# Duplicate experts decided once for all units from 16 claim groups, with a spread built by per-token bf16 matmuls

**Trace summary.** The page is one execution under the profiler, slowest core; times in us unless marked ns, Lnnn a source line. Parts: engine busy times, 40 slices in busy tenths (PEclk is TensorE's granted clock), DMA queues, the critical chain, the costliest instruction groups (busy, mean ns, idle before and its releaser), DMA issues.

```text
span 726.2 us, 6515 instructions; the slowest of 8 cores (719.0 to 726.2 us)
## 1 busy us (share of the span) xinstructions
PE 508.2 (70%) x2508; PEld 220.0 (30%) x2508; DVE 376.3 (52%) x752; ACT 85.1 (12%) x267; POOL 206.0 (28%) x135
## 2 busy tenths in 40 slices
PE   3899998998666766597913036323396788999984
PEld 0122323343111212255603034121241434544321
DVE  0500597411000100239889999999995856484002
ACT  0000012542000010011010013300141010100000
POOL 0000000000000000004483546855687652335600
PEclk9999999999999999898865556555597679989998
DMA  8999999999999999999999999999999999969994
GB/s 259 343 340 345 334 340 342 342 341 331 345 339 337 346 339 342 342 329 344 340 343 335 333 340 341 337 344 324 344 331 337 338 345 329 325 237 301 338 344 171
DMA packets 35221, 238.89 MB, mean 329 GB/s; under 512 B 5497, under 2 KB 5753, under 8 KB 6301
## 3 DMA queue, kind: packets, MB, share of 16 engines
q0 software_dynamic: 18432, 122.38, 49.7%
q1 hardware_dynamic: 16758, 116.09, 47.0%
HBM read 249.78 MB, written 0.52 MB: 345 GB/s over the span
## 4 chain that ended last, share of the span: by engine, by line
DMA 35%; DVE 32%; PE 25%; issue 4%; POOL 2%; ACT 1%; SPq 1%; DVEq 0%; POOLq 0%
DMA ring<-weights 25%; DVE ring L1338 13%; PE sc L758 7%; DMA ring<-exp_v,expert_v 6%; PE z L419 5%; DMA ring<-exp_u,expert 4%; DVE prod L1051 2%; DVE uc L1052 2%; PE yps L714 2%; DVE hot_a L1217 2%; PE z L702 2%; DVE claims L1223 2%; PE tr L687 2%; POOL ring L389 1%; PE z L469 1%
## 5 line engine op out<-in xcount | busy, mean ns | idle before, releaser
L385 POOL DMA_INDIRECT ring<-exp_u,expert x64 | 118.2, 1847 | 288.2 <-DVE expert L1206 208.0
L1338 DVE SCALAR_TENSOR_TENSOR ring<-ring,x 128x2048 f32<-128x2048 f32 x64 | 144.0, 2287 | 15.4 <-DMA ring<-exp_u,expert 15.2
L758 PE MATMUL sc<-ring,spread 128*64 128x512 f32 x512 | 126.1, 639 | 15.9 <-DMA ring<-exp_v,expert_v 15.9
L389 POOL DMA_INDIRECT ring<-exp_v,expert_v x64 | 86.3, 1348 | 76.4 <-PE sc L758 56.7
L419 PE MATMUL z<-ring,xT 128*64 128x512 f32 x384 | 90.3, 601 | 19.0 <-DMA ring<-weights 19.0
L758 PEld LDWEIGHTS sc<-ring,spread 128*64 128x64 f32 x512 | 36.0, 145 | 92.8 <-issue 65.7
L673 PE MATMUL sc<-claims,hot_a 128*128 128x128 f32 x128 | 22.5, 358 | 53.0 <-DVE claims L1223 53.0
L419 PEld LDWEIGHTS z<-ring,xT 128*64 128x64 f32 x384 | 24.7, 136 | 70.7 <-issue 37.5
L702 PE MATMUL z<-table,hot_at 128*128 128x256 f32 x128 | 39.5, 450 | 8.7 <-ACT z L909 8.7
L419 PE MATMUL z<-ring,mT 128*64 128x512 f32 x128 | 31.0, 604 | 16.1 <-DMA ring<-weights 15.4
L714 PE MATMUL yps<-posts,hot_a 128*128 128x64 f32 x128 | 23.2, 366 | 24.7 <-DVE posts L1310 24.7
(11 more groups left out here) (256 smaller groups left out, 552.4 us busy)
## 6 DMA issues: line engine op xcount, KB each, us to landing
ring<-weights SPq DMA_DIRECT2D x108, 1024.0 KB, 33.3
xT<-x_t SPq DMA_DIRECT2D x1, 1152.0 KB, 11.5
ring<-exp_u,expert POOLq DMA_INDIRECT x64, 23.3
ring<-exp_v,expert_v POOLq DMA_INDIRECT x64, 16.8
out<-y SPq DMA_DIRECT2D x2, 256.0 KB, 2.0
xT<-x_t SPq DMA_DIRECT2D x1, 384.0 KB, 3.8
par<-params SPq DMA_DIRECT2D x1, 272.0 KB, 13.7
con<-consts SPq DMA_DIRECT2D x1, 172.0 KB
```

The source lines that it names most:

```text
L385: pool.indirect_dma_start(ring[n % RING][:, :], None, exp_u, bass.IndirectOffsetOnAxis(ap=expert[:, unit, k:k + 1], axis=0)).then_inc(gath ...
L389: pool.indirect_dma_start(ring[n % RING][:, :], None, exp_v, bass.IndirectOffsetOnAxis(ap=expert_v[:, unit, k:k + 1], axis=0), bounds_chec ...
L758: m = pe.matmul(sc[T * e:T * e + T, b, :], spread[:, unit, k, :], w[:, c:c + B], start=False, stop=last)
L1338: dve.scalar_tensor_tensor(out=row, in0=row, scalar=1.0, in1=x2[:].rearrange("p c f -> p (c f)"), op0=ALU.mult, op1=ALU.mult, accum_out=hi ...
```

**Timings so far.**

| | before |
|---|---|
| time, median of 3 runs | 727.68 us (726.80 to 729.14) |
| the profiled execution | 728.03 us, span 726.2 us |
| spans of the cores | 719.0 to 726.2 us |
| mean granted TensorE clock, the two dies | 0.857, 0.855 |
| PE, DVE, ACT, POOL busy | 508.2, 376.3, 85.1, 206.0 us |
| moved by DMA | 238.89 MB, mean 329 GB/s |
| chain that ended last | DMA 35%, DVE 32%, PE 25% |

**Task.**

```python
def _peer_chunk(xc, w_peer_q, sub_keys_1, sub_keys_2, expert_u, expert_v):
    C = xc.shape[0]
    q = (xc @ w_peer_q).reshape(C, PEER_HEADS, 2, HALF_KEY)      # 8 heads, 2048 wide x
    s1 = jnp.einsum('chd,nd->chn', q[:, :, 0], sub_keys_1)        # 128 keys on each side
    s2 = jnp.einsum('chd,nd->chn', q[:, :, 1], sub_keys_2)
    v1, i1 = lax.top_k(s1, TOPK)                                  # TOPK = 16
    v2, i2 = lax.top_k(s2, TOPK)
    cand = (v1[..., :, None] + v2[..., None, :]).reshape(C, PEER_HEADS, TOPK * TOPK)
    cidx = (i1[..., :, None] * N_KEYS + i2[..., None, :]).reshape(C, PEER_HEADS, TOPK * TOPK)
    best, pos = lax.top_k(cand, TOPK)
    eidx = jnp.take_along_axis(cidx, pos, axis=-1).reshape(C, PEER_HEADS * TOPK)
    g = jax.nn.softmax(best, axis=-1).reshape(C, PEER_HEADS * TOPK)
    h = jnp.einsum('cd,ced->ce', xc, expert_u[eidx])              # 16384 experts, 8 KB a row
    a = jax.nn.gelu(h, approximate=False) * g
    return jnp.einsum('ce,ced->cd', a, expert_v[eidx])

for l in range(DEPTH):                                            # DEPTH = 1
    mix = _mixer(x, ...)       # input projection, causal convolution and window attention, output projection
    x = _layer_norm(ALPHA * x + mix, ...)
    x = _layer_norm(ALPHA * x + _peer(x, ...), ...)
```

**Change tried.** A claim group is now four tiles of one unit: 16 groups, each with a matrix of its own (128 keys by 128 keys). A group in which an expert was claimed twice gives zero for it (`merge`), and the table is the largest name over all groups (`make_table`). Every unit's one-hot matrix is turned right behind its claim and kept in bf16; the table is kept as two bf16 parts. All 16 look-ups run in one row (`look_up(n)`, `cut(n)`, `sum_up(n)`), and one `decide` covers all 64 v tiles. Every pick then has an owner (itself, or the largest name), and the spread of two units at a time is built by matmuls per token: a one-hot of owner partitions (`hot_p`) times a one-hot of owner tiles that carries the coefficient in three bf16 parts (`make_posts`, `post`), 192 matmuls for each of two phases, copied out by ScalarE (`spread_out`). Phase 0 is made before the first v tile, phase 1 during those of unit 1. The diff, without its buffers and semaphores:

```diff
-HALVES = 2
-LOOKS = TOPK // 2
+CLASH = CLAIM + PICKS
+GROUPS = 4
+PER = TOPK // GROUPS
+PICKED = UNITS * TOPK
+PHASES = 2
+SPAN = PICKED // PHASES
+LOTS = 4
+LOT = T // LOTS
 ABSENT = 1 << 20
...
                 pe.wait_ge(first_ready, unit + 1)
                 pe.wait_ge(claims_ready, unit + 1)
+                if unit >= 2:
+                    pe.wait_ge(sums_out, unit - 1)
                 for k in range(TOPK):
-                    c = NKEY * (unit // 2)
-                    m = pe.matmul(sc[:, 0, c:c + NKEY], hot_a[:, k, :], claims[:, k, :], start=unit % 2 == 0 and k == 0,
-                                  stop=unit % 2 == 1 and k == TOPK - 1)
+                    c = NKEY * (k // PER)
+                    m = pe.matmul(sc[:, unit % 2, c:c + NKEY], hot_a[:, k, :], claims[:, k, :], start=k % PER == 0,
+                                  stop=k % PER == PER - 1)
                 m.then_inc(claimed, 1)
 
             def turn_first(unit):
 
-                pe.wait_ge(again_ready, unit + 1)
-                for group in range(4):
-                    n = 4 * unit + group
-                    if n < 2:
-                        pe.wait_ge(rq_t_ready, UNITS)
-                    else:
+                pe.wait_ge(rq_t_ready, min(unit + 2, UNITS))
+                for group in range(GROUPS):
+                    n = GROUPS * unit + group
+                    if n >= 2:
                         pe.wait_ge(first_t_ready, n - 1)
-                    for q in range(4):
-                        m = pe.transpose(tr[:, group % 2, P * q:P * q + P], hot_a[:, 4 * group + q, :], ident)
+                    for q in range(PER):
+                        m = pe.transpose(tr[:, group % 2, P * q:P * q + P], hot_a[:, PER * group + q, :], ident)
                     m.then_inc(first_turned, 1)
 
-            def look_up(unit, lo, hi):
-
+            def look_up(n):
+
+                if n < 2:
+                    pe.wait_ge(ln_set, 8)
+                else:
+                    pe.wait_ge(look_read, n - 1)
                 pe.wait_ge(table_ready, 1)
-                for group in range(lo, hi):
-                    n = LOOKS * unit + group
-                    if n < 2:
-                        pe.wait_ge(ln_set, 8)
-                    else:
-                        pe.wait_ge(look_read, n - 1)
-                    pe.wait_ge(first_t_ready, 4 * unit + group // 2 + 1)
-                    for q in range(2):
-                        c = HALVES * NKEY * q
-                        m = pe.matmul(z[:, group % 2, c:c + HALVES * NKEY], hot_at[:, 2 * group + q, :],
-                                      table[:, :, :].rearrange("p h b -> p (h b)"), start=True, stop=True)
-                    m.then_inc(looked, 1)
-
-            def post(unit):
-
-                pe.wait_ge(posts_ready, unit + 1)
-                if unit == 0:
-                    pe.wait_ge(keys_read, UNITS - 1)
+                pe.wait_ge(first_t_ready, n + 1)
+                for q in range(PER):
+                    for part in range(2):
+                        m = pe.matmul(z[:, n % 2, NKEY * q:NKEY * q + NKEY], hot_at[:, n // GROUPS, PER * (n % GROUPS) + q, :],
+                                      table[:, part, :], start=part == 0, stop=part == 1)
+                m.then_inc(looked, 1)
+
+            def turn_slots(dst, src, done):
+
+                for e in range(2):
+                    lo, hi = T * e, T * e + T
+                    m = pe.matmul(dst[lo:hi, :], src[lo:hi, :], con[lo:hi, K_IDENT + lo:K_IDENT + hi], start=True, stop=True)
+                m.then_inc(done, 1)
+
+            def turn_owners():
+
+                pe.wait_ge(owner_ready, 1)
+                pe.wait_ge(keys_read, UNITS)
+                turn_slots(yps[:, 0:T], owner[:, :], owner_turned)
+
+            def turn_coefs(phase):
+
+                pe.wait_ge(coef_ready, phase + 1)
+                pe.wait_ge(keys_read, UNITS)
+                turn_slots(misc[:, T * phase:T * phase + T], coef[:].rearrange("p u k -> p (u k)"), coef_turned)
+
+            def post(phase, lot):
+
+                n = LOTS * phase + lot
+                pe.wait_ge(posts_ready, phase + 1)
+                pe.wait_ge(hot_p_ready, lot // 2 + 1)
+                if n < 2:
+                    pe.wait_ge(look_read, UNITS * GROUPS)
                 else:
-                    pe.wait_ge(gates_ready, unit)
-                for k in range(TOPK):
-                    m = pe.matmul(yps[:, 0:UNITS * TOPK], hot_a[:, k, :], posts[:, k, :], start=k == 0, stop=k == TOPK - 1)
+                    pe.wait_ge(spread_ready, n - 1)
+                for i in range(LOT):
+                    t = LOT * lot + i
+                    for part in range(3):
+                        m = pe.matmul(z[:, n % 2, SPAN * i:SPAN * i + SPAN], hot_p[t // (T // 2)][:, t % (T // 2), :],
+                                      posts[part][:, :, t], start=part == 0, stop=part == 2)
                 m.then_inc(posted, 1)
 
...
+                    turn_first(unit - 1)
...
             for unit in range(UNITS - 2, UNITS):
                 claim_experts(unit)
-            turn_first(0)
-            look_up(0, 0, LOOKS)
-            post(0)
+                turn_first(unit)
+            for n in range(UNITS * GROUPS):
+                look_up(n)
+            turn_owners()
+            pe.wait_ge(sums_out, UNITS)
             for b in range(2):
                 pe.matmul(sc[:, b, :], alpha_i[:, :], x1[:, b, :], start=True, stop=False)
-            beside = {
-                (0, 0): lambda: turn_first(1), (0, 2): lambda: look_up(1, 0, 2), (0, 13): lambda: post(1),
-                (1, 0): lambda: turn_first(2), (1, 6): lambda: turn_first(3),
-                (1, 13): lambda: post(2), (2, 3): lambda: post(3),
-            }
-            for group in range(2, LOOKS):
-                beside[0, 2 + group] = lambda group=group: look_up(1, group, group + 1)
-            for pair in range(LOOKS // 2):
-                beside[1, 1 + pair] = lambda pair=pair: look_up(2, 2 * pair, 2 * pair + 2)
-                beside[1, 7 + pair] = lambda pair=pair: look_up(3, 2 * pair, 2 * pair + 2)
+            turn_coefs(0)
+            for lot in range(LOTS):
+                post(0, lot)
+            beside = {(1, 2): lambda: turn_coefs(1)}
+            for lot in range(LOTS):
+                beside[1, 6 + 2 * lot] = lambda lot=lot: post(1, lot)
             for unit in range(UNITS):
                 for k in range(TOPK):
                     if (unit, k) in beside:
                         beside[unit, k]()
                     w = slot(n_v(unit, k))
                     if k == 0:
-                        pe.wait_ge(spread_ready, unit + 1)
+                        pe.wait_ge(spread_ready, LOTS * (unit // (UNITS // PHASES) + 1))
...
+            def claims_out(unit):
+
+                act.wait_ge(claimed, unit + 1)
+                act.activation(claim_sums[unit][:, :], sc[:, unit % 2, :], ACT.Copy).then_inc(sums_out, 1)
+
             def first_out(unit):
 
-                for group in range(4):
-                    act.wait_ge(first_turned, 4 * unit + group + 1)
-                    if unit:
-                        act.wait_ge(looked, LOOKS * (unit - 1) + 2 * group + 2)
-                    act.activation(hot_at[:, 4 * group:4 * group + 4, :].rearrange("p k s -> p (k s)"), tr[:, group % 2, :],
-                                   ACT.Copy).then_inc(first_t_ready, 1)
-
-            def sum_up(unit):
-
-                for group in range(LOOKS):
-                    act.wait_ge(look_cut, LOOKS * unit + group + 1)
-                    for q in range(2):
-                        for half in range(HALVES):
-                            k, c = 2 * group + q, NKEY * (HALVES * q + half)
-                            m = act.activation(z[:, group % 2, c:c + NKEY], z[:, group % 2, c:c + NKEY], ACT.Copy,
-                                               accum_out=found[:, half, k:k + 1])
-                    m.then_inc(look_read, 1)
-
-            def table_out():
-
-                act.wait_ge(claimed, UNITS)
-                act.activation(table[:, :, :].rearrange("p h b -> p (h b)"), sc[:, 0, 0:HALVES * NKEY], ACT.Copy)\
-                    .then_inc(table_ready, 1)
+                claims_out(unit)
+                for group in range(GROUPS):
+                    act.wait_ge(first_turned, GROUPS * unit + group + 1)
+                    act.activation(hot_at[:, unit, PER * group:PER * group + PER, :].rearrange("p k s -> p (k s)"),
+                                   tr[:, group % 2, :], ACT.Copy).then_inc(first_t_ready, 1)
+
+            def sum_up(n):
+
+                act.wait_ge(look_cut, n + 1)
+                for q in range(PER):
+                    k, c = PER * n + q, NKEY * q
+                    m = act.activation(z[:, n % 2, c:c + NKEY], z[:, n % 2, c:c + NKEY], ACT.Copy, accum_out=found[:, k:k + 1])
+                m.then_inc(look_read, 1)
+
+            def spread_out(phase, lot):
+
```

(336 more changed lines are left out.)

25 lines of the change are left out of this document (14 added, 11 removed).

**Effect.** Slower: a run takes 0.73% more time than it did.

| | before | after |
|---|---|---|
| time, median of 4 runs | 727.51 us (726.80 to 729.14) | 733.94 us (733.29 to 734.48) |
| ratio after/before | | 1.0073, interval 1.0045 to 1.0100 |
| the profiled execution, span | 726.2 us | 732.2 us |
| spans of the cores | 719.0 to 726.2 us | 724.8 to 732.2 us |
| PE, DVE, ACT, POOL busy | 508.2, 376.3, 85.1, 206.0 us | 483.2, 328.5, 90.6, 188.8 us |

The predicted 715 us was off by 19 us, and the sign with it: the kernel became 0.73% slower, which is little but clear of the noise. The rows of after that answer to the earlier trace rows, from the page: the gathers move 3.3 MB less (core 3 after against core 0 before; the mean of the cores is 2.9 MB), and the look-ups take 16.3 us instead of 39.5.

What follows compares the result with a forecast made beforehand. The prediction took the kernel to be bound by what its gathers move. Gains of 6.1, 2 and 5.6 us less 1 us of loss made 12.7 us, so 727.7 becomes 715 us, range 707 to 724.

Steps and rivals of the forecast that it cites:

- The bound: From the first u tile to the last v tile, the kernel is bound by what its gathers move; DMA runs at 346 GB/s.
- The tail hole: DMA starves from 640 to 660 us; taking look-ups out of the v tiles closes it, 6.1 us plus 2 us for dips.
- The skipped rows: In the v gathers, the new rule skips some 230 more rows, 1.9 MB, worth 5.6 us at 341 GB/s.
- VectorE's lag: Ahead of the last u tiles, some 17 us more work atop 22 us lag nearly fits the 40 us ring; 1 us lost.
- The other side that it named: Lag outgrows the ring, DMA starves 15 us around unit 2, first v tiles wait; about 730 us; chance of slower 0.07.
- the prediction's estimate of 20 us: In the v tiles, the 192 short bf16 matmuls of phase 1 that stay there take 20 us.

**Why the prediction was wrong.**

**What the change did, stated outright.** It made the kernel 0.73% slower (727.5 to 733.9 us), because VectorE makes the spread of the first two units ahead of the last u tiles, 17 us more work there than before. VectorE frees the ring slots of the u tiles; late by that much, it left the gathers without a slot, and DMA lost 13.9 us between 486 and 552 us where it had lost 1.5 (means of the cores, against 340 GB/s). With that work left out this loss was 1.0 us and the time 719.1 us on a chip where before took 726.4.

**The bound: right.** The prediction said that the kernel is bound by what its gathers move. Outside the stretch where it starved, DMA kept its rate (core 0 after moved 335 GB/s from 552 to 690 us), and fetching every v row, 15.3 MB more, lengthened the mean span by 34.5 us.

**The tail hole: the size was of one core.** The prediction took 8.1 us from closing a hole in the DMA at 640 to 660 us. It did close: core 0 moved 236 GB/s there before and 345 after. But the eight cores had lost 3.7 us on average between 552 and 690 us, only core 0 as much as 9.1, and core 3, which was the slowest afterwards, 1.7. The mean gain was 1.9 us.

**The skipped rows: more than predicted, but not all of it in the time.** 5.6 us were expected from 230 more skipped rows. The mean core moved 2.9 MB less, worth 8.6 us. Part came back: the loss at the end of the span grew from 10.9 to 13.3 us. With every v row fetched the DMA engines stopped together and that loss was 9.5 us, so skipped rows lengthen the end. Before, which skipped nearly as many, had fewer gathers queued: its median v gather took 16.8 us from issue to landing, against 29.9 after, and the signals of its last gather came within 5.1 us, against 11.8. With every v row fetched the queue was deeper still (39.9 us) and these signals came within 1.9 us. So the ragged end goes with skipped rows and a deep queue together; the depth was not changed alone.

**VectorE's lag: the step that failed.** The prediction had the extra work right, "some 17 us", and the lag too, "some 22 us behind the gathers"; on core 0 VectorE finished unit 2 at 517.3 us before and at 533.8 after. It failed in "the ring holds about 40 us, so this should nearly fit; I take 1 us of loss": the loss there grew by 12.4 us. Fourteen slots are 43 us of transfers at 3.08 us each (1 MB at 340 GB/s), but not 43 us of lead. A gather needs its slot from its issue on: even as an idle DMA filled again, the gather issued at 531.0 us on core 3 landed only 9.5 us later, and on core 0 before, with DMA full between 486 and 540 us, gathers took 13 to 17 us from issue to landing. So, as an estimate, about four of the 14 slots must be in flight to keep DMA full (13 / 3.08), and one is being multiplied. The other nine are 28 us, of which up to 25 were already spent (a tile of unit 2 waited 18 to 25 us from its landing to its multiplication). Leaving out 16.7 us of work recovered 12.9 us of loss, so some 3 to 4 us of slack was what the ring had really left, not 18.

**The other side that it named.** The prediction also said that if the lag outgrew the ring, DMA would starve for 15 us around unit 2, the first v tiles would wait for a late spread, and the time would be about 730 us; it gave all slower outcomes a chance of 0.07. That is what happened, except that the wait of the v tiles cost nothing there: on core 3 they landed from 504.0 us and were first multiplied at 532.9, but no gather between 486 and 552 us waited for TensorE.

**What did not cause it.** Two instructions of 4.4 us (`hot_p`) held the gather instructions beside them: these took 5.1 and 4.0 us and ended 0.8 to 0.9 us behind them. Cut into eight pieces between tiles, no gather instruction in the stretch took over 3.1 us, yet DMA still lost 13.5 us there and the time was 730.9 us. The wait for the single decision, 3.5 us, stood unchanged in the run with the spread work left out, which lost 1.0 us. What scaled the loss was VectorE's total: one mask of 2.3 us moved behind the u tiles made it 11.2 us, one one-hot of 4.4 us done twice made it 18.5.

**A link between the two halves, argued and not shown.** With all v rows fetched the loss in the stretch was 8.2 us rather than 14.0. The ring's lead is a number of tiles; with about a fifth of their rows skipped, the first v tiles in it carry less DMA time each, so saving bytes may have shortened the very lead that was missing. No run changed only that.

**What to carry to other kernels.**

A ring's usable lead is its slots less those that must be in flight (landing time at low queue depth, divided by the time of one tile) less the one in use, here 14 - 4 - 1 tiles; subtract the consumer's present lag before moving work ahead of it. Work that VectorE does for later tiles is only free where it has idle time. Before, on core 0, it was busy for all of the 20 us from 500 to 520 us, and for 11.4 of the 20 from 540 to 560, once u and v tiles alternated. Read a hole on every core before counting its repair as a gain.

**What the hardware showed beyond that.**

- A gather instruction of GpSimd took 0.93 to 1.05 us when it started while VectorE was idle or in an instruction of under 0.8 us (core 0 before), mostly 1.8 to 3.0 us when it started beside one of 2.3 us, such as `hidden`, and 5.11 and 4.02 us beside the two 4.4 us instructions from SBUF to SBUF. The Trainium skill, "SBUF — State Buffer", section "SBUF: two separate sides", says that VectorE and GpSimd share a pair of SBUF ports under an exclusive lock, and that GpSimd cannot write the descriptors of its DMAs while VectorE runs an instruction in a 2-port mode, such as an fp32 copy in SBUF. The trace shows such a wait, one gather instruction ending at 501.60 us and the one-hot beside it at 500.74, though the one-hot is a comparison of two inputs and not a copy; that this lock made it wait is not shown. The waiting did not set the kernel's time (see above).
- The three bf16 products of 128x2048 took 3.50 us together, 1.17 each, while the one-hots of the same size from fp32 took 2.28.
- The 192 matmuls of phase 0 (128x128 by 128x32, bf16) took 11.2 us, 58 ns each, at a granted clock of 0.50, the 1.2 GHz level; the four lots of phase 1 took 2.84 to 2.87 us each in the chain, 11.4 us in all, at 1.00, the 2.4 GHz level (the first of them in a window of 0.91). The clock made no difference to them, and the prediction's estimate of 20 us was too high. With the spread work left out, where they read one fixed weight matrix for 32 tokens and the other operand as one contiguous row, the 192 of phase 0 took 5.2 us (core 3), so which operands they read, and how, set their pace; which of the two did is open.
- The signals of the last gather came over 11.8 us when rows were skipped and many gathers queued, and over 1.9 us when none was skipped. The Trainium skill, "DMA: Bandwidth & Descriptors", section "The descriptor swizzle", says that in a transfer of 1 MiB to 128 partitions each DMA engine serves eight fixed partitions. That agrees with ends that even out when nothing is skipped (DMA share 0.91, then 0.05); which engine ended last was not looked at.
